# First norm, state blocks and decays, readout and last norm of a decoder layer moved between engines

## The edit

Four things change. (1) Start: the adds of the first norm go from GpSimd to VectorE, behind all splits of the first unit; squares come behind the eight `x_hi`; the norm's rows and spread come behind unit 1. (2) States: ScalarE makes the blocks, one scaled copy for each sample; VectorE decays the SSD pieces in place ahead of the addition; GpSimd keeps the loads and stores. (3) Readout: masks are 32 columns wide for each sample, cleared by GpSimd and filled by VectorE with four small copies; the output rows of four samples lie in the four quarters of the partitions, and are turned back with 128-row transposes. (4) End: the spread is made twice, in two pairs of banks; VectorE reads the first straight from PSUM for six tiles, ScalarE puts the gain on the last two and copies the second spread, GpSimd multiplies those two; each tile is stored alone.

```diff
@@ -452,9 +459,12 @@
                                           i * (RING // per_tile // 2) + (stage.freed + tile // 2))
                     tile_products(j, blocks, b, operand, (j % per_tile) * blocks, first, last, width,
                                   (ready, ready0) if tile == 0 else None,
-                                  (lambda: norm_spread_pe(norm)) if norm and j == 1 else None).then_inc(unit_done, 1)
-                    if norm and j == 0:
+                                  (lambda: norm_spread_pe(norm)) if norm and norm != "ffn1" and j == 1
+                                  else None).then_inc(unit_done, 1)
+                    if norm and j == (1 if norm == "ffn1" else 0):
                         norm_rows_pe(norm, inv_d)
+                    if norm == "ffn1" and j == 1:
+                        norm_spread_pe(norm)
                     if after:
                         after(i * RING + j)
 
...
@@ -532,6 +542,26 @@
                 mm = nc.tensor.matmul(ps[:, b * BANK + to:b * BANK + to + n], ones, diag[:, t, 0:n],
                                       start=True, stop=True)
             mm.then_inc(spread_done, 1)
+
+        def final_spread_pe():
+
+            nc.tensor.wait_ge(diag_done, NORM_AT["final"] + 1)
+            for b in (4, 2):
+                for t in range(TOKT):
+                    at, n = (NS + t * CH, CH) if t < NCH else (0, NS)
+                    for a in range(2):
+                        lo, hi = max(at, a * HT), min(at + n, (a + 1) * HT)
+                        if lo < hi:
+                            mm = nc.tensor.matmul(ps[:, (b + a) * BANK + lo - a * HT:(b + a) * BANK + hi - a * HT], ones,
+                                                  diag[:, t, lo - at:hi - at], start=True, stop=True)
+                mm.then_inc(spread_done, 1)
+
+        def final_rstd_act():
+
+            for k in range(Y_DVE, DT):
+                nc.scalar.activation(y_out[:, k, :], h[:, k, :], ACT.Copy, scale=gain("final", k)).then_inc(y_gained, 1)
+            nc.scalar.wait_ge(spread_done, NORM_AT["final"] + 2)
+            nc.scalar.activation(two(rstd[:, :]), tile_halves(2), ACT.Copy).then_inc(rstd_done, 1)
 
         def norm_rstd_act(name, b=4):
             w = NORM_COLS[name]
...
@@ -1272,6 +1303,8 @@
 
         def state_dve(p):
 
+            if p >= HR:
+                decay_dve(p)
             nc.vector.wait_ge(outer_done, p + 1)
             outer, piece = ps[:, 4 * BANK:4 * BANK + PIECE], state[:, BUFFER[p % 3], :]
             if p < HR:
...
@@ -1292,33 +1325,34 @@
             if p == HR:
                 nc.tensor.wait_ge(y_rows_done, 1)
             if p < HR:
-                n, w, out = NS, P, bank(7, P, p * P, rows=NS)
-                mask = [q_mask[:, (p * NS + b) * NS:(p * NS + b + 1) * NS] for b in range(NS)]
+                w, at, steps, masks = P, p * P, 2, q_mask[:, p]
             else:
-                g, q = (p - HR) // 2, (p - HR) % 2
-                n, w, out = NS // 2, 4 * HP, bank(7, 4 * HP, g * 4 * HP, rows=NS)
-                mask = [c_mask[:, (g * NS + 4 * q + b) * NS:(g * NS + 4 * q + b + 1) * NS] for b in range(4)]
-            for b in range(n):
-                mm = nc.tensor.matmul(out, mask[b], state[:, BUFFER[p % 3], b * w:(b + 1) * w],
-                                      start=b == 0 and (p < HR or q == 0), stop=b == n - 1 and (p < HR or q == 1))
+                g, half = (p - HR) // 2, (p - HR) % 2
+                w, at, steps, masks = 4 * HP, g * 4 * HP, 1, c_mask[:, g, 4 * half:4 * half + 4]
+            for s in range(steps):
+                for j in range(4):
+                    b = 4 * s + j
+                    out = ps[QUAD * j:QUAD * (j + 1), 7 * BANK + at:7 * BANK + at + w]
+                    first, last = (s == 0, s == 1) if p < HR else (half == 0, half == 1)
+                    mm = nc.tensor.matmul(out, masks[:, b, :], state[:, BUFFER[p % 3], b * w:(b + 1) * w],
+                                          start=first, stop=last)
             mm.then_inc(y_done, 1)
 
         def masks_dve():
-            nc.vector.wait_ge(smp_loaded, 16)
+            nc.vector.wait_ge(masks_clear, 1)
             nc.vector.wait_ge(xc_done, 9)
             nc.vector.wait_ge(rot_done, 8)
-            column = own_column.rearrange("p (a b) -> p a b", a=NS).unsqueeze(1)
-            for out, source, n in ((q_mask, q_t[:, :, 0:NS], HR), (c_mask, cb[:, SG:2 * SG, 0:NS], SG)):
-                ins = nc.vector.tensor_tensor(out.rearrange("p (h a b) -> p h a b", h=n, a=NS),
-                                              source.unsqueeze(3).to_broadcast([P, n, NS, NS]),
-                                              column.to_broadcast([P, n, NS, NS]), ALU.mult)
+            for s in range(2):
+                own = slice(4 * s, 4 * s + 4)
+                nc.vector.tensor_copy(q_mask[:, :, own, s], q_t[:, :, own])
+                ins = nc.vector.tensor_copy(c_mask[:, :, own, s], cb[:, SG:2 * SG, own])
             ins.then_inc(masks_done, 1)
 
         def y_rows_act(n):
             nc.scalar.wait_ge(y_done, HR * (n + 1))
             if n:
                 nc.scalar.wait_ge(y_back, 1)
-            nc.scalar.activation(y_rows, bank(7, rows=NS), ACT.Copy).then_inc(y_rows_done, 1)
+            nc.scalar.activation(y_rows, bank(7), ACT.Copy).then_inc(y_rows_done, 1)
 
         def y_back_pe(n):
             nc.tensor.wait_ge(y_rows_done, n + 1)
...
@@ -1349,20 +1393,36 @@
             return nc.gpsimd.tensor_tensor(out, fold[0:rows, 0:n].unsqueeze(2).to_broadcast([rows, n, P]),
                                            ones[0:rows, :].unsqueeze(1).to_broadcast([rows, n, P]), ALU.mult)
 
+        def block_act(p):
+
+            if p == 0:
+                nc.scalar.wait_ge(vs_done, 1)
+            if p >= 2:
+                nc.scalar.wait_ge(outer_done, p - 1)
+            if p == HR:
+                nc.scalar.wait_ge(smp_lo_done, 1)
+            if p < HR:
+                n, w, source, at = NS, P, vs[:, p * P:(p + 1) * P], 0
+            else:
+                g, q = (p - HR) // 2, (p - HR) % 2
+                n, w, source, at = 4, 4 * HP, xdts_hi[:, g * 4 * HP:(g + 1) * 4 * HP], 4 * q
+            for b in range(n):
+                ins = nc.scalar.activation(blocks_hi[:, p % 2, b * w:(b + 1) * w], f32(source), ACT.Copy,
+                                           scale=fold[0:R3, at + b:at + b + 1])
+            ins.then_inc(block_done, 1)
+
+        def decay_dve(p):
+
+            g, q = (p - HR) // 2, (p - HR) % 2
+            piece = state[:, BUFFER[p % 3], :].rearrange("p (b h c) -> p b h c", b=4, h=4)
+            nc.vector.wait_ge(state_loaded[p % 3], 16 * (p // 3 + 1))
+            if p == HR:
+                nc.vector.wait_ge(decb_done, 1)
+            nc.vector.tensor_tensor(piece, piece,
+                                    decb[:, :].rearrange("p (b h) -> p b h", b=NS)[:, 4 * q:4 * q + 4, 4 * g:4 * g + 4]
+                                    .unsqueeze(3).to_broadcast([P, 4, 4, HP]), ALU.mult).then_inc(state_decayed, 1)
+
         def smp_pool():
-            def block(p):
-
-                if p >= 2:
-                    nc.gpsimd.wait_ge(outer_done, p - 1)
-                if p < HR:
-                    n, w, source, own = NS, P, vs[:, p * P:(p + 1) * P], fold[0:R3, 0:NS]
-                else:
-                    g, q = (p - HR) // 2, (p - HR) % 2
-                    n, w, source, own = 4, 4 * HP, xdts_hi[:, g * 4 * HP:(g + 1) * 4 * HP], fold[0:R3, 4 * q:4 * q + 4]
-                nc.gpsimd.tensor_tensor(blocks_hi[:, p % 2, :].rearrange("p (b c) -> p b c", b=n),
-                                        f32(source).unsqueeze(1).to_broadcast([R3, n, w]),
-                                        own.unsqueeze(2).to_broadcast([R3, n, w]), ALU.mult).then_inc(block_done, 1)
-
             def of_piece(retention, ssd, p):
                 if p < HR:
                     return A[retention][p]
...
@@ -1401,22 +1450,18 @@
             for t in (ks_hi, bs_hi, xdts_hi):
                 nc.gpsimd.memset(f32(t[:, :]), 0.0).then_inc(smp_clear, 1)
             load(1)
+            nc.gpsimd.wait_ge(unit_done, W_XK.u0)
+            nc.gpsimd.memset(q_mask[:, :, :, :], 0.0)
+            nc.gpsimd.memset(c_mask[:, :, :, :], 0.0).then_inc(masks_clear, 1)
             nc.gpsimd.wait_ge(ssd_s_done, NCH)
             nc.gpsimd.dma_start(A["o_ssm_p"], ssd_s[:, :]).then_inc(ssm_stored, 16)
-            block(0)
-            block(1)
             nc.gpsimd.wait_ge(ssm_stored, 16)
             load(2)
             nc.gpsimd.wait_ge(smp_lo_done, 1)
-            nc.gpsimd.wait_ge(unit_done, W_XK.u0)
             nc.gpsimd.memset(f32(inv_parts), 0.0).then_inc(pick_h_made, 1)
             spread_ones(pick_h, LOW + HR, HR).then_inc(pick_h_made, 1)
             for p in range(PIECES):
                 store(p)
-                if p + 2 < PIECES:
-                    block(p + 2)
-                    if p + 2 >= HR:
```

(77 more changed lines are left out.)

## The program it belongs to

```python
def rmsnorm(x, gain):
    y = xf * lax.rsqrt(jnp.mean(xf * xf, axis=-1, keepdims=True) + EPS)
    return y * gain
...
h = x + 0.5 * swiglu(rmsnorm(x, ffn1_norm))
...
# a sample token: retention, 4 heads, state 128 x 128 for each of 8 samples
S = gamma_h * S + k v^T;            y = q S
# a sample token: SSD, 8 heads, 2 groups, state 64 x 128 for each of 8 samples
S = exp(dt * A) * S + (dt x) B^T;   y = S C + D_skip * x
...
h = h + 0.5 * swiglu(rmsnorm(h, ffn2_norm))
y = rmsnorm(h, final_norm)
```

## Baseline

| | before |
|---|---|
| median of three runs | 1307.49 us (1304.12 to 1308.12) |
| the profiled execution | 1307.49 us |
| its span in the trace | 1305.7 us |
| PE busy | 1262.5 us (97%) |
| DVE, ACT, POOL busy | 623.5, 425.6, 99.4 us |
| mean granted TensorE clock | 0.987 |
| chain that ended last | PE 92%, DVE 4%, issue 2%, ACT 2% |

### One profiled run, no edit

How to read it: one execution, slowest core, us unless ns; L and a number is a source line. 1 busy time by engine, 2 the same in 40 slices (tenths; PEclk the granted TensorE clock), 3 DMA queues, 4 the chain that set the end, 5 groups by cost and what they waited for, 6 DMA issues and landing times.

```text
span 1305.7 us, 24167 instructions
## 1 busy us (share of the span) xinstructions
PE 1262.5 (97%) x10107; PEld 1204.1 (92%) x10107; DVE 623.5 (48%) x833; ACT 425.6 (33%) x566; POOL 99.4 (8%) x100
## 2 busy tenths in 40 slices
PE   6999999999999999999879999999999999999996
PEld 5999999999999979998746999679999999999995
DVE  6444444443324618866886642445444444442222
ACT  5322222322222223356423422433534333332211
POOL 4000000000001000034451010100000000000000
PEclk8999999999999999999989999999999999999998
DMA  4323222332222212222545345712222222242201
GB/s 152 112 82 96 96 81 96 108 112 88 91 83 94 98 63 76 68 101 66 183 173 181 130 177 211 306 49 81 82 97 89 87 96 91 86 134 97 100 23 66
DMA packets 34338, 140.43 MB, mean 108 GB/s; under 512 B 4032, under 2 KB 4224, under 8 KB 31856
## 3 DMA queue, kind: packets, MB, share of 16 engines
q1 hardware_dynamic: 28512, 109.31, 24.9%
q0 software_dynamic: 5776, 30.41, 6.2%
HBM read 130.65 MB, written 9.06 MB: 107 GB/s over the span
## 4 chain that ended last, share of the span: by engine, by line
PE 92%; DVE 4%; issue 2%; ACT 2%; DMA 0%; DVEq 0%; SPq 0%; ACTq 0%
PE ps L414 28%; PE ps L416 28%; PE ps L415 27%; PE ps L1873 1%; PE ps L1811 1%; PE ps L1302 1%; DVE x_lo L553 1%; PE ps L532 1%; PE ps L1774 1%; DVE q_t L1452 1%; PE ps L1036 1%; PE ps L506 1%; PE ps L1965 0%; ACT w_hi L367 0%; DVE w_lo L377 0%
## 5 line engine op out<-in xcount | busy, mean ns | idle before, releaser
L414 PE MATMUL ps<-x_lo,w_hi 128*128 128x260 f32 (+1 forms) x1984 | 570.7, 288 | 17.4 <-DVE x_lo L553 11.3
L416 PE MATMUL ps<-x_hi,w_hi 128*128 128x260 f32 (+1 forms) x1984 | 563.8, 284 | 0.0
L415 PE MATMUL ps<-x_hi,w_lo 128*128 128x260 f32 (+1 forms) x1984 | 562.2, 283 | 0.0
L414 PEld LDWEIGHTS ps<-x_lo,w_hi 128*128 128x128 f32 x1984 | 376.7, 190 | 23.4 <-DVE w_lo L377 11.4
L415 PEld LDWEIGHTS ps<-x_hi,w_lo 128*128 128x128 f32 x1984 | 376.6, 190 | 2.0 <-issue 1.9
L416 PEld LDWEIGHTS ps<-x_hi,w_hi 128*128 128x128 f32 x1984 | 376.8, 190 | 0.0
L377 DVE TENSOR_TENSOR w_lo<-w_raw,w_hi 128x1024 fp32r<-128x1024 f32 (+1 forms) x188 | 248.0, 1319 | 107.4 <-ACT w_hi L367 100.9
L367 ACT ACTIVATE w_hi<-w_raw 128x1024 fp32r<-128x1024 f32 (+1 forms) x184 | 203.1, 1106 | 151.6 <-PE ps L416 119.2
L414 PE MATMUL ps<-gu_lo,w_hi 128*128 128x260 f32 x704 | 198.9, 283 | 0.0
L415 PE MATMUL ps<-gu_hi,w_lo 128*128 128x260 f32 x704 | 198.7, 282 | 0.0
L416 PE MATMUL ps<-gu_hi,w_hi 128*128 128x260 f32 x704 | 198.4, 282 | 0.0
(11 more groups left out here) (314 smaller groups left out, 1315.4 us busy)
## 6 DMA issues: line engine op xcount, KB each, us to landing
w_raw<-in_w_up SPq DMA_DIRECT2D x88, 512.0 KB, 3.4
w_raw<-in_w_down SPq DMA_DIRECT2D x32, 704.0 KB, 4.1
cache<-in_cache POOLq DMA_DIRECT2D x11, 1024.0 KB, 8.0
v_early<-in_cache POOLq DMA_DIRECT2D x5, 1024.0 KB, 8.4
w_raw<-in_w_qk SPq DMA_DIRECT2D x8, 512.0 KB, 3.5
w_raw<-in_w_xbc SPq DMA_DIRECT2D x8, 512.0 KB, 3.4
w_raw<-in_w_gz SPq DMA_DIRECT2D x8, 512.0 KB, 3.5
w_raw<-in_w_xk SPq DMA_DIRECT2D x8, 512.0 KB, 3.5
```

Source lines behind the costliest of these rows:

```text
L414: nc.tensor.matmul(out, w_h, m_l, start=start, stop=False)
L415: nc.tensor.matmul(out, w_l, m_h, start=False, stop=False)
L416: return nc.tensor.matmul(out, w_h, m_h, start=False, stop=stop)
```

## A guess before measuring

TensorE was taken to bound nearly the whole kernel, but mostly VectorE's chain the sample states. Middle 13, start 1 and end 1 us off: 1307.5 - 13 - 1 - 1 = 1292.5 us, range 1286 to 1300.

## On the chip

New time over old: 0.9887, so faster.

The changed kernel takes 1291.1 us (median of four runs, 1290.09 to 1293.84) against 1307.47 us before (1304.12 to 1308.12): a ratio of 0.9887, 95% interval 0.9871 to 0.9903. It is faster, by about 16.4 us, and the time lies in the forecast range (1286 to 1300 us).

The account below looks back on a forecast made before the run.

Parts of the forecast that it names:

- the two engines keep each other out: Sample states: VectorE's gates, 17.4 us with four tiny ones, are long only beside GpSimd's blocks and decays; one normally takes 0.68.
- VectorE sets the pace of the stage: Sample states, 620 to 700 us: the chain of waits runs mostly through VectorE; TensorE is busy 68.3 us of 80.
- The size of the middle: Sample states: VectorE's chain about 13 us shorter, TensorE 11 us less work; 13 us taken off in all.
- The first term: Sample states, VectorE: gates give 14 us, the weight split up to 4, decays cost 4 x 1.3; about 13 us shorter.
- parallel limits: Sample states: VectorE's chain and TensorE's work both fall by 11 to 13 us, so 13 us comes off.
- The readout's price: Sample states, TensorE: readout takes 16.7 us, some 2 us a piece; should fall to 0.5 a piece, saving 11 us.
- The start: First unit and norm: unit 0 ends about 6 us sooner, TensorE then waits about 5 us; 1 us gained.
- The end: Final norm: spread read from PSUM saves 0.7 us, six tiles 1.4, but GpSimd's two meet VectorE; 1 us gained.
- The other side: ScalarE's blocks and VectorE's decays delay weight splits, start loses 3 us, quarters bring nothing: 1311 us; slower by over 0.3%: 0.03.

## Review

### Why the prediction was right, and where two of its steps were off

**The main cause.** The kernel got 16.4 us faster (1307.47 to 1291.1 us) because GpSimd no longer reads SBUF while VectorE runs operations with two inputs in SBUF. With the blocks moved to ScalarE and the decays to VectorE, and nothing else changed, the kernel took 1293.89 us against 1306.87, 13.0 us less. With twelve useless multiplications of constants put back on GpSimd in the changed kernel, it took 1309.66 us; with memsets in their place, which only write and keep GpSimd about as long, 1291.54 us. In the stage of the sample states the gate multiplications of 128x512 fell from 2.79 and 4.65 us to 0.74, and a weight split from 5.10 to 1.23. TensorE's granted clock in the stage rose along with it, from 0.94 to 1.00. How much of the gain passes through the clock was not measured, but it is not the cause: the fastest execution of the kernel before, at a mean clock of 0.990, took 1303.9 us, and the slowest with the blocks and decays moved, at 0.991, took 1293.9.

**That the two engines keep each other out** was read rightly, from an operation that took 4.65 us where its shape takes 0.7, and only where GpSimd computed. The Trainium skill, page "SBUF — State Buffer", section "Who interferes with whom", states it as a rule: a VectorE instruction with two SBUF inputs contends with a GpSimd instruction that reads SBUF, not with one that only writes. Both halves hold here: 18.6 us lost with reads, none with writes. The state update of 128x1024, with one input in PSUM, took 1.20 to 1.22 us in every kernel, beside GpSimd's reading or not. The section also says that the order of issue decides which of the two blocks the other. The records here do not show that plainly: a gate is recorded as started at 652.84 us, GpSimd's block at 653.17, and the gate still ended at 657.49, behind the block and the decay that followed it. The measurement decides; what was counted as a start may not be the moment at which the ports are taken, and that stayed untried.

**That VectorE sets the pace of the stage** was right. Each step is a round: weight split, state update, addition, two gates on VectorE, then a square and the next split on ScalarE. The step with a 4.65 us gate lasted 10.1 us before and 6.2 after, 3.9 less, with nothing else moved.

**The size of the middle was too small.** It was put at 13 us: VectorE's chain 13 us shorter, TensorE's work 11 us less, and as both limits fell by 11 to 13 us, 13 in all. The traces give 17.0 us, from one addition that both have near 399 us to another ahead of the final norm. The first term was right: 18.6 us of stretching gone, less four decays of 1.3 us that VectorE now does ahead of its updates, is about 13.3, and moving them alone measured 13.0 (13.5 between the same two additions). What failed is the step that took the two as parallel limits. The readout stands in the same chain as VectorE in the last steps of the stage: there VectorE waited 1.69, 1.42 and 1.25 us for TensorE's next product behind a long readout. With the blocks and decays moved alone, 1.08 and 0.68 us of such waits stayed, and one of 1.88 us for the next weights' high part had come; in the changed kernel all three are gone, and between the same two additions it is another 3.6 us faster. So the short readout adds to the rest. Not all of the 1.69 us was the readout's: the products just ahead of it ran at the lower clock, 0.43 us each where the next ones took 0.24.

**The readout's price** in TensorE time was right and nearly worthless by itself. It was forecast to fall by 11 us, though with 0.5 us for each of eight pieces the sum gives 12.7; it fell from 16.7 to 5.2, of which some 1.5 us is one piece read out at the lower clock before (3.36 us in place of 1.9). Alone the short readout changed the time from 1306.87 to 1305.9 us, within the noise (interval of the ratio 0.9984 to 1.0003). VectorE held the stage, and of the 3.3 us that the last steps gained, part went to a wait of 1.29 us for the next stage's weights and to a closing stretch of 15.7 us where 15.0 is usual with the old end (the norm's row sums took 1.95 us in place of 1.28, since the clock had already fallen to its lower level). The Trainium skill, page "TensorE: Matmul & The Clock Gate", section "Why this matters for your kernels", lists matmuls of 32 output rows in separate column groups as running together, 2.38 times as fast for three; this trace agrees in kind, eight in 0.64 us where eight of 8 rows took 1.9.

**The start** was put at 1 us and gave none that can be shown: 0.67 us between these two traces, but over all eight traces taken the same addition near 399 us stood at 398.97 to 399.53 with the old start and at 398.71 to 400.07 with the new. Unit 0 was indeed much faster: eight `x_lo` took 5.45 us without a break, where four had taken 6.90, and TensorE's 2.93 us of idle time was gone. But the first eviction still needs the norm, and the norm's rows began at 21.9 us where they had begun at 23.9. TensorE then idled 2.85 us for the diagonal and 1.58 us for the first eviction, and that is what the faster unit 0 was spent on. The granted clock, 1.00 up to 22 us, was 0.60 on average from 29.4 to 34 us, so mostly at the lower of its levels (1.2 GHz, 0.50), as the forecast had thought possible. But it is no new cost: the kernel before had such a stretch too, 0.52 on average from 17.4 to 24 us, where TensorE was at work.

**The end** had the wrong sign: 1 us of gain was counted, and it cost 1.2 us in the trace and 1.4 us in time (1289.46 us with the old end beside 1290.88 with the new one). Six tiles on VectorE did end earlier, 10.3 us behind the last addition of squares and not 12.0. But the two spreads take TensorE 5.29 us in place of 2.30 for one, so `rstd` is ready late, and GpSimd's two multiplications of 1.27 us end at 12.2 us, later than VectorE had. Then comes a closing in which SyncE waits 1.8 us where it had waited 0.2. The forecast watched VectorE, but the last to finish is now GpSimd. Issuing its stores from SyncE changed nothing (1290.88 us); that the longer closing comes from GpSimd's late work is likely, as it came and went with that work in every kernel, but it was not isolated.

**The other side** that was named, 1311 us, needed ScalarE's small operations to hold up the weight splits. They took 2.44 us a block for the first four pieces, more than the 1.5 forecast (1.70 for the others), and held up no split: VectorE's wait for the high part of the weights stayed at 1.64 us a step. Once they stood in front of something else: ScalarE, busy without a break since the first block, came 0.7 us late to the samples' values (`xdts_hi`), and VectorE waited 2.02 us for them in place of 1.33.

**Part of the hit is luck.** The sum missed the time by 1.4 us because its errors cancelled: the middle was 4 us too small, and start and end together, put at 2 us of gain, gave a loss of about 0.5.

### What to carry to other kernels

An operation of VectorE that takes several times what its shape takes elsewhere, with no wait in front of it, is a sign to look at GpSimd's timeline for the same microseconds; moving GpSimd's reads elsewhere can pay even when VectorE and ScalarE get more to do. When two engines take turns in a stage, look at which waits stand in the one chain before you treat them as separate limits: gains in one chain add up, and a gain on the engine that waits is worth little until the other is free. At the end of a kernel, follow each helper to its own finish: the last one counts, not the one that was relieved.

### What the runs showed of the hardware that was not expected

- GpSimd is blocked as well. Its block of 1.91 us took 5.23 us when VectorE ran a reciprocal of 3.33 us and a weight split beside it (kernel before, 681.13 us). It ended 1.7 us after that split did. Unblocked it would have been done at 683.04, before the split began at 683.47, so by these records the reciprocal, which reads one input, held it up too.
- A memset of GpSimd over 1024 columns (0.96 us) beside VectorE's two-input operations stretches neither.
- TensorE's granted clock fell to its lower level for 3.4 us three times in the stage before the change, each time during or shortly behind an idle time of TensorE of 2.7 to 3.8 us. In the trace of the changed kernel it did not fall there at all.
- SyncE's last wait is 1.8 us in each kernel whose last computing engine is GpSimd, and 0.2 us in each that ends on VectorE.
